# The rotary swap in the q/k projections: a product on TensorE, or four signed row copies on ScalarE

### Which function is being tuned?

```python
def rope(x, pos):
    half = HEAD_DIM // 2                       # 32
    ...
    x1, x2 = xf[..., :half], xf[..., half:]
    return jnp.concatenate([x1 * cos - x2 * sin, x2 * cos + x1 * sin], axis=-1)

q = rope((h @ w_q).reshape(B, T, N_Q_HEADS, HEAD_DIM), pos)     # 1024 -> 3072
kv = rms_norm(x, g_kv) @ w_kv                                   # 1024 -> 2048
k_new = rope(kv[..., :kv_width].reshape(B, T, N_KV_HEADS, HEAD_DIM), pos)
```

### What does the change do?

Before, ScalarE copies each projected half (128 rows x 264) out of PSUM into `rawT` (4 buffers). TensorE multiplies it with the signed permutation `rot` into banks 4 and 5, VectorE multiplies that PSUM result with `sin`, GpSimd makes `rawT * cos`, and VectorE adds the two. After, ScalarE writes `rawT` (2 buffers) and, with four more copies of 32 rows, which read PSUM at the partner rows and scale with -1 or +1, the swapped half `rotT` (2 buffers in SBUF). VectorE multiplies `rotT` with `sin` in place. GpSimd and the final add stay, and TensorE has no rotation.

```diff
@@ -228,8 +228,8 @@
         ktok = at(QEND, 2, D)
         k_prod = [at(QEND + D * i, D) for i in range(2)]
         q_hi = over("q_hi", "phase", BLK, [P, D], F32R)
-        rawT = at(BLK + D, 4, NT)
-        rot_a = at(BLK + D + 4 * NT, NT)
+        rawT = at(BLK + D, 2, NT)
+        rotT = at(BLK + D + 2 * NT, 2, NT)
         s_soft = at(BLK + D, 387)
         sm = [at(BLK + 1152 * i, NG, 384) for i in range(2)]
         woT = at(0, KC, NT)
@@ -625,13 +625,6 @@
                 if m == 1:
                     mm.then_inc(pair_used, 1)
 
-            def rotate(r):
-
-                if r >= 2:
-                    pe.wait_ge(rot_done, r - 1)
-                pe.wait_ge(lin_raw, r + 1)
-                pe.matmul(bank[4 + r % 2][:, 0:NT], rot, rawT[:, r % 4, :], start=True, stop=True).then_inc(rot_summed, 1)
-
             def query_rows(g):
 
                 pe.wait_ge(rot_done, KC * (g + 1))
@@ -689,8 +682,6 @@
                 for m in range(2):
                     i = 2 * c + m
                     lin_half(c, m)
-                    if 2 <= i < 34:
-                        rotate(i - 2)
                     for g in range(NG):
                         if turn_at(g) == i:
                             query_rows(g)
@@ -1097,9 +1088,14 @@
                     if c >= LIN - 4:
                         act.activation(vraw[:, r - 2 * (LIN - 4), :], src, ACT.Copy).then_inc(lin_raw, 1)
                         continue
-                    if r >= 4:
-                        act.wait_ge(rot_done, r - 3)
-                    act.activation(rawT[:, r % 4, :], src, ACT.Copy, scale=(SCALE if c < 4 * NG else 1.0)).then_inc(lin_raw, 1)
+                    if r >= 2:
+                        act.wait_ge(rot_done, r - 1)
+                    scale = SCALE if c < 4 * NG else 1.0
+                    act.activation(rawT[:, r % 2, :], src, ACT.Copy, scale=scale)
+                    for to, sign in ((0, -1.0), (HD // 2, 1.0), (HD, -1.0), (HD + HD // 2, 1.0)):
+                        at_ = to + HD // 2 if sign < 0 else to - HD // 2
+                        ins = act.activation(rotT[to:to + HD // 2, r % 2, :], src[at_:at_ + HD // 2, :], ACT.Copy, scale=sign * scale)
+                    ins.then_inc(lin_raw, 1)
                 if c == 4 * NG - 1:
                     operand_high(3, tHi, hT)
                 highs(min(i_lin + c + 1 + PAIRS, i_wo))
@@ -1458,10 +1454,10 @@
             def rope(r):
 
                 out = qT[:, r, :] if r < NG * KC else kT[:, r - NG * KC, :]
-                dve.wait_ge(rot_summed, r + 1)
-                link(dve.tensor_tensor(rot_a, bank[4 + r % 2][:, 0:NT], sin, ALU.mult))
+                dve.wait_ge(lin_raw, r + 1)
+                link(dve.tensor_tensor(rotT[:, r % 2, :], rotT[:, r % 2, :], sin, ALU.mult))
                 dve.wait_ge(cos_done, r + 1)
-                dve.tensor_tensor(out, out, rot_a, ALU.add).then_inc(rot_done, 1)
+                dve.tensor_tensor(out, out, rotT[:, r % 2, :], ALU.add).then_inc(rot_done, 1)
                 dve.wait_ge(rot_done, r + 1)
 
             def query_low(g):
@@ -1784,7 +1780,7 @@
 
                 out = qT[:, r, :] if r < NG * KC else kT[:, r - NG * KC, :]
                 pool.wait_ge(lin_raw, r + 1)
-                pool.tensor_tensor(out, rawT[:, r % 4, :], cos, ALU.mult).then_inc(cos_done, 1)
+                pool.tensor_tensor(out, rawT[:, r % 2, :], cos, ALU.mult).then_inc(cos_done, 1)
 
             def halve(t):
 
```

### What does the profiler show before the change?

The page is one execution under the profiler, slowest core; times in us unless marked ns, Lnnn a source line. Parts: engine busy times, 40 slices in busy tenths (PEclk is TensorE's granted clock), DMA queues, the critical chain, the costliest instruction groups (busy, mean ns, idle before and its releaser), DMA issues.

```text
span 1817.4 us, 22939 instructions
## 1 busy us (share of the span) xinstructions
PE 1627.1 (90%) x8712; PEld 1323.3 (73%) x8712; DVE 1251.6 (69%) x1092; ACT 983.4 (54%) x881; POOL 135.0 (7%) x130
## 2 busy tenths in 40 slices
PE   6869999799897669789999999999999999999991
PEld 3459999498784446578788788788787887887881
DVE  2464543668772442478788788788787887887884
ACT  1134432333332332367677677677676776776771
POOL 0000000026431311100000000000000000000001
PEclk9679999899998759789999999999999999999996
DMA  9965545945468025689999899899899998998972
GB/s 322 349 211 186 180 151 180 304 159 199 161 226 305 0 70 210 243 307 368 333 381 381 309 395 375 309 388 378 310 391 353 345 382 306 388 379 310 387 287 85
DMA packets 249295, 513.45 MB, mean 283 GB/s; under 512 B 9977, under 2 KB 69545, under 8 KB 249217
## 3 DMA queue, kind: packets, MB, share of 16 engines
q1 hardware_dynamic: 243691, 492.49, 75.4%
q0 software_dynamic: 4768, 17.37, 2.5%
q10 hardware_dynamic: 766, 2.65, 0.4%
HBM read 498.58 MB, written 14.35 MB: 282 GB/s over the span
## 4 chain that ended last, share of the span: by engine, by line
PE 76%; DVE 12%; ACT 3%; issue 3%; POOL 3%; DMA 2%; SPq 0%; POOLq 0%; DVEq 0%; ACTq 0%
PE wide L477 22%; PE wide L478 21%; PE wide L479 21%; POOL phase L1787 2%; ACT w_hi L1219 2%; DVE phase L1491 2%; PE wide L537 2%; DVE w_lo L1715 2%; PE wide L526 1%; PE wide L910 1%; POOL phase L1793 1%; DVE w_lo L393 1%; DMA ring<-in_cache_v 1%; PE wide L758 1%; DMA ring<-in_ada_mix_w 1%
## 5 line engine op out<-in xcount | busy, mean ns | idle before, releaser
L1715 DVE TENSOR_TENSOR w_lo<-ring,w_hi 128x2048 fp32r<-128x2048 f32 x336 | 768.3, 2290 | 162.1 <-ACT w_hi L1219 161.7
L1219 ACT ACTIVATE w_hi<-ring 128x2048 fp32r<-128x2048 f32 x336 | 643.5, 1920 | 267.8 <-PE wide L479 267.7
L477 PE MATMUL wide<-w_hi,xe_hi 128*128 128x512 f32 x896 | 355.7, 397 | 6.7 <-DVE xe_lo L1720 5.0
L479 PE MATMUL wide<-w_hi,xe_lo 128*128 128x512 f32 x896 | 350.2, 391 | 0.0
L478 PE MATMUL wide<-w_lo,xe_hi 128*128 128x512 f32 x896 | 349.8, 390 | 0.0
L477 PE MATMUL wide<-tHi,w_hi 128*128 128x264 f32 x672 | 198.4, 295 | 28.2 <-DVE mLo L1409 28.2
L478 PE MATMUL wide<-mLo,w_hi 128*128 128x264 f32 x736 | 212.6, 289 | 0.0
L477 PE MATMUL wide<-w_hi,upT_hi 128*128 128x512 f32 x448 | 184.4, 412 | 27.7 <-DVE upT_lo L1730 27.7
L393 DVE TENSOR_TENSOR w_lo<-ring,w_hi 128x2048 fp32r<-128x2048 f32 (+1 forms) x58 | 138.3, 2388 | 99.6 <-ACT w_hi L973 99.1
L477 PEld LDWEIGHTS wide<-w_hi,xe_hi 128*128 128x128 f32 x896 | 168.9, 188 | 45.0 <-DVE w_lo L1715 6.2
L479 PEld LDWEIGHTS wide<-w_hi,xe_lo 128*128 128x128 f32 x896 | 168.7, 188 | 36.1
(11 more groups left out here) (276 smaller groups left out, 1727.8 us busy)
## 6 DMA issues: line engine op xcount, KB each, us to landing
ring<-in_moe_w SPq DMA_DIRECT2D x336, 1024.0 KB, 7.0
ring<-in_ffn_w SPq DMA_DIRECT2D x30, 1024.0 KB, 5.4
ring<-in_ada_mix_w SPq DMA_DIRECT2D x24, 1024.0 KB, 7.8
ring<-in_ada_ffn_w SPq DMA_DIRECT2D x24, 1024.0 KB, 14.2
ring<-in_w_q SPq DMA_DIRECT2D x12, 1024.0 KB, 8.6
ring<-in_cache_k SPq DMA_DIRECT2D x24, 512.0 KB, 4.9
ring<-in_cache_v SPq DMA_DIRECT2D x24, 512.0 KB, 6.7
ring<-in_w_kv SPq DMA_DIRECT2D x8, 1024.0 KB, 6.4
```

The lines of the kernel that those rows point to most:

```text
L477: pe.matmul(out, a[0], b[0], start=start, stop=False, skip_group_check=True)
L479: return pe.matmul(out, a[1], b[0], start=False, stop=stop, skip_group_check=True)
L1219: act.activation(w_hi[:, (NSPLIT + k) % PAIRS, :], ring[:, slot, :], ACT.Copy).then_inc(hi_done, 1)
L1715: dve.tensor_tensor(w_lo[:, i, :], ring[:, slot, :], w_hi[:, i, :].bitcast(F32), ALU.subtract).then_inc(lo_done, 1)
```

### How long did it take before?

| | |
|---|---|
| median of 3 runs | 1830.06 us (1827.14 to 1832.4) |
| profiled execution: time / span | 1819.31 us / 1817.4 us |
| TensorE matmul busy, whole span | 1627.1 us (90%) |
| VectorE / ScalarE / GpSimd busy | 1251.6 (69%) / 983.4 (54%) / 135.0 us (7%) |
| TensorE busy in 420 to 440 us, of 20 us | 19.54 us |
| VectorE / ScalarE / GpSimd busy there | 16.65 / 5.51 / 12.26 us |
| granted TensorE clock there | 1.00 |

### What did the forecast say?

In the projection stage TensorE was taken to pace eleven rotated halves without a tile, a VectorE and GpSimd ring most of the 21 with one. Removal -7, sine product +7, a little for later ScalarE results: +1, 1831 us, range 1822 to 1841.

### Did it help?

The kernel now needs 0.62% more time.

| | before | after |
|---|---|---|
| median of 20 runs | 1826.01 us | 1835.22 us |
| ratio of after to before | | 1.0062, 95% interval 1.0043 to 1.0081 |
| profiled execution: span | 1817.4 us | 1841.4 us |

A forecast was written before the change was run, and what follows sets the result against it.

The forecast's parts named there:

- ScalarE's work is hidden: Projection stage: 128 added copies, some 50 us, are hidden in the tile stretch and just about eat the gain's margin before it.
- a little: Projection stage: small addition for ScalarE's later results, taking the sum of -7 + 7 to +1 us.
- what the removal is worth: Projection stage: removing 32 TensorE rotations saves 11 x 0.45 = 5.0 us, perhaps another 2 us in a few tile halves.
- the ring of VectorE and GpSimd: 21 tile halves: key product, GpSimd halving and cosine product, final add, next key product make most of the chain; TensorE follows.
- the sine product and GpSimd: Tile halves: reading SBUF twice, the product excludes GpSimd, adding 0.43 us where the ring leads; about 7 us, up to 9.

### Why the kernel became slower, and where the prediction missed

**The main cause.** The kernel became 0.62% slower (interval 0.43 to 0.81%), because the change cut the buffers of the projected half-slabs from four to two while it gave ScalarE four more copies to do in each (a slab is 1 MB of weights, worked off in two halves). Together these close a ring: ScalarE's copies of a half wait for the final rotary add of the half two back; VectorE does that add behind its split subtraction; that needs the high part of a weight slab; ScalarE makes it behind its copies. One turn takes 7.7 us per slab, where TensorE needed 6.7. The changed kernel with buffers four deep (the raw half goes straight to its place in the result to make room; instructions and their sizes stay) ran level with the kernel before (0.9998, interval 0.9976 to 1.0020), and its projection stage (from the first raw copy to the last value copies) was 8.6 us shorter than that of the changed kernel (176.7 us against 185.3). The kernel before with the four copies (result not used) and two buffers, rotations kept on TensorE, was 0.68% slower (interval 0.39 to 0.96%), 7.2 us of it in the stage. With the copies and four buffers the ratio was 1.0016, and with two buffers and no copies 1.0009, both with 1 inside their intervals, and the stage grew by 1.6 and 0.1 us: it takes both.

**The forecast and the time.** I forecast 1831 us from 1830, a change of +1; measured was a median of 1835 us against 1826, and about +11 by the ratio. The time lay in the range of 1822 to 1841 us, and that is luck as far as the cause goes: a slower kernel was given a chance of 0.25, and the sum had no term for the wait that made it slower. The forecast of next to no change was wrong.

**Step that failed: ScalarE's work is hidden.** I priced it right: 128 copies at about 0.39 us, some 50 us; the profile has 48.9 us at 382 ns, and 32 rows cost as much as 128 (391 ns). I compared the sum per slab, 5.9 us, with TensorE's 5.8 and with the 9.9 of a slab with tiles (between whose halves the scores against the key cache run), and concluded that it was covered there and just fitted before the tiles, with "a little" for later results. That is a comparison of loads. The changed wait stood in the diff, from the rotation four halves back to the one two halves back, and I did not follow it round. Followed round from rows that were at hand (five copies 1.95 us, split 1.92, subtraction 2.29, sine product and add 0.9), it gives over 7 us per slab against 6.7. With four buffers the load before the tiles was just what I had said: a slab every 5.92 us.

The Trainium skill ("ScalarE: Activation LUTs", section "What ACT_TABLE_LOAD costs") states that an instruction with immediate scale and bias takes a fixed time plus 0.833 ns per element of the free dimension, 186 ns + 0.833 N, and the estimate by it for 264 elements is 406 ns. The trace has 4 to 6% less: 382 ns for 32 rows and 391 ns for 128.

**Step that held, with a size too large: what the removal is worth.** I took 0.45 us for each of eleven halves without a tile, and 2 us more, 7 us together. Without the rotations and with nothing in their place the stage was 3.9 us shorter and the kernel 0.29% faster (interval 0.15 to 0.44%). The first nine halves gave 4.0 us, which is nine times 0.45. The two where queries are turned gave nothing: the second took 9.1 us as before, and the first lost 0.6 us, with a granted clock of 0.92 there against 1.00 before. With less work on TensorE the clock fell in a place where it had not. About as much, 0.5 us, was won where the operand changes from queries to keys. In the tile stretch a slab took 9.9 us with or without rotations, although TensorE was busy for 19.5 of 20 us there: the ring of VectorE and GpSimd led.

**Step that held, with its size put in the wrong place: the sine product and GpSimd.** I forecast that a sine product with two SBUF operands and GpSimd's work would exclude each other, for 0.43 us in each tile half, about 7 us. They do so in part: the product took 1.14 us beside GpSimd's halving where it took 0.42 from PSUM, and with the swapped rows written to PSUM instead the tile slab fell from 10.3 to 9.9 us. But that is 0.22 us a half, not 0.43, as part of the product still seems to overlap: it ended 0.29 us after the halving, and the cosine product behind it took 0.21 us more than before. Over the tile stretches that was 3.7 us: the runs of 8, 4, 4 and 8 key products (one for each tile of cached keys), first to last, took 1.5, 0.7, 0.7 and 1.3 us more than before, of which 0.4 in the very last interval are not the product's (they stay with the swapped rows in PSUM). Some 2 us more (an estimate, two thirds of the 3.1 us that came back before the tiles with the rows in PSUM; the rest is the shorter copies) came where I had not looked for them, before the tiles, where the same product was a link of the new ring.

The Trainium skill ("SBUF — State Buffer", section "SBUF: two separate sides") says of VectorE and GpSimd that an operation of VectorE "with two SBUF inputs (only against a GpSimd op that reads SBUF)" and one of GpSimd take turns at a shared port pair, that the first has it for its whole instruction, and that the later one blocks. The trace agrees in kind: a product with one input from PSUM kept 0.42 us beside GpSimd, and with both from SBUF took 1.14. In size it shows less than whole instructions in turn: the 0.43 us product ended 0.29 us after the halving that it waited for.

**The sum.** By stages: -3.9 us for the removal; about +3.7 for the exclusion in the tile stretch; +8.6 that go away with four buffers, so the ring (with the 2 us of the sine product in it); and 2.9 more that stay with four buffers. Together that is the +11.3 of the stage. Of the 2.9, 2.0 lie before the tiles, where ScalarE is then nearly full (33.1 of 35.5 us busy), and 1.1 where the operand changes from queries to keys; ScalarE's added load and a clock that is low there for longer can both be behind the latter, and they were not separated. My sum had the first two cancel, which they nearly do, at half their forecast size, and left out the third.

### What carries over to other kernels?

- When a diff changes both the length of an engine's work and the depth of a buffer, follow the wait for the buffer round until it comes back to where it began, and add the durations on the way; compare that turn with the slab time of the leading engine. Busy shares don't show it: in the slowed stretch no engine was busy for more than 82% of the time, and TensorE had been busy for all of it before.
- Work taken from a busy engine is worth something only in the stretches where that engine ends the waits. Leaving the work out altogether is a cheap way to learn the ceiling; here it was 4 us of the stage, about as much as the replacement cost in the stretches with tiles. And look at the granted clock of TensorE in both traces: here, without the rotations, it fell to 0.92 in a part where TensorE led.
- Moving an operand from PSUM to SBUF is not free while GpSimd runs: look at what VectorE's new second SBUF operand runs beside.

### What did the runs show of the hardware that was not expected?

- Two raw copies of ScalarE in a row, same rows, took 0.67 us together before. Five copies in a row whose rows shift against each other took 1.96 us, 0.39 each, with nothing of the 0.1 us overlap. Which property of the copies takes the overlap away is open.
- A copy of 32 rows to PSUM took 358 ns and one to SBUF 382 ns, both out of PSUM.
- The granted clock of TensorE fell to 0.50 in the tile stretch of the changed kernel (432 to 434 us), behind 1.83 us of idle time. In the kernel before without its rotations it fell to 0.50 as well (432 to 434 us), behind 1.45 us. Before, with the rotation there and 0.46 us idle, it stayed at 1.00. The tile slabs took 10.3 us all the same, as TensorE did not lead there.
- The exclusion costs less than the instruction's length: a 0.42 us product pushed the work behind it back by about 0.2 to 0.3 us.
